# S5 outputs computed in four 32-row strips and turned back, with the input phase reordered

### What does this kernel compute?

```python
mod = silu(c) @ w_ada + b_ada                    # adaLN: sh1, sc1, gt1, sh2, sc2, gt2
x = x_sample + grid_pos_embed(rows)
hn = rmsnorm(x, norm1) * (1.0 + sc1) + sh1

def s5_direction(u, h0, a, log_dt, b, c, reverse):
    # u: tokens x 64 groups x 16; states: 64 groups x 64, complex
    dt = exp(log_dt)
    a_bar = exp(a * dt)
    b_bar = ((a_bar - 1.0) / a)[..., None] * b
    bu = einsum('blgp,gnp->blgn', u, b_bar)
    # a_bar * h0 is added to the first (or last) position
    _, hs = lax.associative_scan(_scan_combine, (a_seq, bu), reverse=reverse, axis=1)
    y = einsum('blgn,gpn->blgp', real(hs), c_re) - einsum('blgn,gpn->blgp', imag(hs), c_im)
    return y, h_fin
```

### Which lines change?

In the input phase four of the adaLN row loads are queued between the slices of x, and TensorE takes their products between the sums of squares. The copy of the window on GpSimd moves ahead of the slot tables, the table steps move between slices or behind the low halves, and ScalarE's negation moves behind the norm. In the S5 phase the outputs are made with inputs and states as the stationary operand, 32 columns for each of 4 groups, and the weights moving, so that the result has (group, chunk) as rows; ScalarE copies it out, and one transpose turns it. The kernel rows are stored in reverse order. In the DeltaNet phase the last group loads further tiles ahead.

```diff
@@ -406,9 +406,12 @@
                     sync.dma_start(x[:, k, :], K.i["x"][k * P:(k + 1) * P, :]).then_inc(s_x[k], 16)
+                    if k >= 4:
+                        n = k - 4
+                        sync.dma_start(ada_raw[:, n, :], K.i["w_ada_rows"][0, n]).then_inc(s_row[n], 16)
                     if k == 1:
                         sync.dma_start(pos_cols[:, :, :, :].rearrange("p k s c -> p k (s c)"), K.i["pos_cols"]).then_inc(s_pos_cols, 16)
-                for n in range(2 * KT):
+                for n in range(4, 2 * KT):
                     if n >= ADA_ROWS:
@@ -435,6 +438,8 @@
                 pool.memset(K.cond[:, :, :], 0.0).then_inc(s_ones, 1)
+                pool.wait_ge(s_added, KT)
+                pool.tensor_copy(K.xw[:, :, :], x[:, :, WIN0 + HALO:WIN0 + HALO + W]).then_inc(s_xw, 1)
                 pool.wait_ge(s_tri, 80)
@@ -460,8 +465,6 @@
                 pool.drain().then_inc(s_fac, 1)
-                pool.wait_ge(s_added, KT)
-                pool.tensor_copy(K.xw[:, :, :], x[:, :, WIN0 + HALO:WIN0 + HALO + W]).then_inc(s_xw, 1)
                 for k in range(1, KT, 2):
@@ -470,17 +473,22 @@
             def _(pe):
+                def rows(n):
+                    pe.wait_ge(s_row[n % ADA_ROWS], 16 * (n // ADA_ROWS + 1))
+                    at = n // KT * ADA_ROW
+                    ada_row_products(K, pe, n % KT, ada_raw[:, n % ADA_ROWS, :], mod_ps[:, at:at + ADA_ROW]).then_inc(s_row_used, 1)
+
                 pe.wait_ge(s_ones, 3)
+                pe.wait_ge(s_silu, 1)
                 for k in range(KT):
                     pe.wait_ge(s_sq, k + 1)
                     for c, (c0, cn) in enumerate(PROJ):
                         mm = pe.matmul(sums[:, c, 0:cn], K.ones[:, :], sq[:, k % 2, c0:c0 + cn], start=k == 0, stop=k == KT - 1)
                     mm.then_inc(s_sum, 1)
-                pe.wait_ge(s_silu, 1)
-                for n in range(2 * KT):
-                    pe.wait_ge(s_row[n % ADA_ROWS], 16 * (n // ADA_ROWS + 1))
-                    at = n // KT * ADA_ROW
-                    ada_row_products(K, pe, n % KT, ada_raw[:, n % ADA_ROWS, :], mod_ps[:, at:at + ADA_ROW]).then_inc(s_row_used, 1)
+                    if k >= 4:
+                        rows(k - 4)
+                for n in range(4, 2 * KT):
+                    rows(n)
                 pe.wait_ge(s_row_sum, 1)
@@ -528,10 +536,6 @@
                     act.activation(sq[:, k % 2, :], x[:, k, :], ACT.Square).then_inc(s_sq, 1)
-                    if k == 5:
-                        act.wait_ge(s_a8, 1)
-                        am = field("a8_minus_im")[:, :, :, 1:]
-                        act.activation(am, am, ACT.Copy, scale=-1.0).then_inc(s_a8, 1)
                 act.wait_ge(s_ba, 16)
@@ -539,6 +543,9 @@
                 act.activation(rstd[:, :], rstd[:, :], ACT.Exp, scale=-0.5).then_inc(s_r, 1)
+                act.wait_ge(s_a8, 1)
+                am = field("a8_minus_im")[:, :, :, 1:]
+                act.activation(am, am, ACT.Copy, scale=-1.0).then_inc(s_a8, 1)
                 act.wait_ge(s_mul, 1)
@@ -703,22 +710,16 @@
 
+                    if k == 0:
+                        first_powers()
                     if k == 1:
-                        first_powers()
-                        further("pa_re", "pa_im", 1, 1)
-                        further("pa_re", "pa_im", 2, 2)
+                        further("cos", "sin", 1, 1)
+                        further("cos", "sin", 2, 2)
                     if k == 2:
-                        further("pa_re", "pa_im", 4, 4)
-                        further("cos", "sin", 1, 1)
-                    if k == 3:
-                        further("cos", "sin", 2, 2)
                         further("cos", "sin", 4, 4)
-                    if k == 5:
+                    if k == KT - 1:
                         further("cos", "sin", 8, 8)
                         chunk_powers()
-                    if k == KT - 1:
-                        further("cos", "sin", 16, 8)
-                        input_factors()
 
@@ -757,6 +758,10 @@
                     low(k)
+                for n, m in ((1, 1), (2, 2), (4, 4)):
+                    further("pa_re", "pa_im", n, m)
+                further("cos", "sin", 16, 8)
+                input_factors()
 
@@ -982,7 +987,7 @@
                             sync.dma_start(s0[:, d, :, :], K.i["state_delta"][d, PAIR * g:PAIR * g + PAIR].rearrange("h k v -> k h v")).then_inc(s.state_in, 16)
-                    last = max(c[2] for c in plans[g + 1].chunks) + RAW
+                    last = max(c[2] for c in plans[g + 1].chunks) + RAW + (PAIRS if g == HEADS - 1 else 0)
                     while q <= min(last, len(K.tiles) - 1):
...
@@ -1663,17 +1669,21 @@
         decay = f("scan_decay", [P, DG, POS5])
-        pq, psw, h = f("pq", [P, 2, DG, NCW]), f("p_swapped", [P, DG, NCW]), f("h_block", [P, DG, NCW])
+        pq, psw = f("pq", [P, 2, DG, NCW]), f("p_swapped", [P, DG, NCW])
+        h_padded, y_rows = f("h_block", [P, DG * NCW + PAD]), f("y_rows", [P, P])
+        h = h_padded[:, 0:DG * NCW].rearrange("p (n c) -> p n c", c=NCW)
         fin, h0 = f("s5_first", [P, 2, G_S5]), f("h0", [P, 2, G_S5])
         tab = f("s5_records", [P, T_RING, 2, RECORD])
         ada_raw = f("ada_raw_2", [P, ADA_RAW, KT, P])
         bank = K.ps("s5_banks", [P, 8, 512], st)
         x = bank[:, 0:GB, 0:2 * X5].rearrange("p g (d c) -> p d g c", d=2)
         turned = bank[:, 5:7, :].rearrange("p b (g c) -> p (b g) c", c=P)
-        y_ps = bank[:, 7, 0:GB * NCW].rearrange("p (n c) -> p n c", c=NCW)
+        y_rows_ps = bank[:, 7, 0:P]
+        y_ps = bank[:, 7, P:2 * P].rearrange("p (n c) -> p n c", c=32)[:, :, 0:NCW]
         rows_ps = bank[:, 4, 0:KS * P_S5]
-        mod_ps = bank[:, 7, GB * NCW:GB * NCW + N_ADA]
+        mod_ps = bank[:, 7, 2 * P:2 * P + N_ADA]
         s_t = [K.sem(f"s5_t_{i}") for i in range(T_RING)]
+        s_yt, s_ytc = K.sem("s5_y_rows"), K.sem("s5_y_rows_copied")
         s_h0, s_gate = K.sem("s5_h0_in"), K.sem("gate_read")
...
@@ -1824,7 +1834,7 @@
                     if b >= CC_RING:
-                        pool.wait_ge(s_y, b - CC_RING + 1)
+                        pool.wait_ge(s_yt, b - CC_RING + 1)
                     if b:
...
@@ -1899,15 +1910,19 @@
                     pe.wait_ge(s_h, b + 1)
-                    back = slice(None, None, -1)
-                    a = 1 + NCW + NCX
                     for g in range(GB):
-                        pe.matmul(y_ps[:, g, :], m[:, b % M_RING, g, :], u[:, b % U_RING, g, a:a + NCW][:, back], start=True, stop=False, skip_group_check=True)
-                        for d in range(2):
+                        taps = m[:, b % M_RING, g, :].rearrange("p (t c) -> p t c", c=P_S5)[:, ::-1, :]
+                        pe.matmul(y_rows_ps[32 * g:32 * g + 32, :], u[:, b % U_RING, g, X_WIN[0]:X_WIN[0] + 32], taps, start=True, stop=False, skip_group_check=True)
+                    for d in range(2):
+                        for g in range(GB):
                             n = d * GB + g
-                            order = back if d else slice(None)
-                            mm = pe.matmul(y_ps[:, g, :], flat(late(b, n)), h[:, n, order], start=False, stop=d == 1, skip_group_check=True)
-                    mm.then_inc(s_y, 1)
+                            mm = pe.matmul(y_rows_ps[32 * g:32 * g + 32, :], h_padded[:, n * NCW:n * NCW + 32], flat(late(b, n)), start=False, stop=d == 1, skip_group_check=True)
+                    mm.then_inc(s_yt, 1)
+
+                def turn_outputs(b):
+
+                    pe.wait_ge(s_ytc, b + 1)
+                    pe.transpose(bank[:, 7, P:2 * P], y_rows[:, :], K.ident[:, :]).then_inc(s_y, 1)
 
@@ -1938,7 +1953,10 @@
                         turn_weights(b + 2)
+                    if b:
+                        turn_outputs(b - 1)
                 outputs(NB - 1)
+                turn_outputs(NB - 1)
 
@@ -1953,12 +1971,19 @@
                         act.wait_ge(s_kj, b)
-                    act.activation(ks[:, :, :].rearrange("p k c -> p (k c)"), rows_ps, ACT.Copy).then_inc(s_ks, 1)
+                    act.activation(ks[:, :, :], rows_ps.rearrange("p (k c) -> p k c", c=P_S5)[:, ::-1, :], ACT.Copy).then_inc(s_ks, 1)
 
                 def swap(dst, src, sign=-1.0):
 
                     act.activation(dst[0:64], src[64:P], ACT.Copy, scale=-sign)
                     return act.activation(dst[64:P], src[0:64], ACT.Copy, scale=sign)
+
+                def output_rows(b):
+
+                    act.wait_ge(s_yt, b + 1)
+                    if b:
+                        act.wait_ge(s_y, b)
+                    act.activation(y_rows[:, :], y_rows_ps, ACT.Copy).then_inc(s_ytc, 1)
 
@@ -2009,10 +2034,13 @@
                         signs(b + 2)
+                    if b:
+                        output_rows(b - 1)
                     act.wait_ge(s_edge, b + 1)
                     swap(edge_swapped[:, :], edge[:, :, 1]).then_inc(s_esw, 1)
```

(12 more changed lines are left out.)

### Where does the old version spend its time?

One profiled execution on the slowest core, in us unless ns is written; L12 is line 12 of the kernel. 1 busy time (PEld: TensorE's weight loads), 2 busy tenths in 40 slices (PEclk: granted clock), 3 DMA queues, 4 the chain that ended last, 5 costly groups with the idle time before them and its releaser, 6 DMA issues. The chain is left out here.

```text
span 1449.4 us, 30991 instructions; the slowest of 8 cores (1430.3 to 1449.4 us)
## 1 busy us (share of the span) xinstructions
PE 1109.9 (77%) x10810; PEld 916.2 (63%) x10810; DVE 893.0 (62%) x1980; ACT 583.0 (40%) x1258; POOL 456.2 (31%) x546
## 2 busy tenths in 40 slices
PE   3523988878878788879998778577778777689997
PEld 1202675557556665657666568476667776679997
DVE  5854767465765667575324236788878825566764
ACT  3233364334633263436433233222232306456653
POOL 1534224032222305131414154566777500000000
PEclk8755999699988998889999978655555558879999
DMA  8370130002010111012322277334445217847774
GB/s 247 86 272 12 63 95 17 17 15 88 1 31 16 37 52 31 16 30 59 67 68 52 44 202 232 111 99 121 115 122 142 80 48 192 293 161 228 258 245 152
DMA packets 91112, 152.83 MB, mean 105 GB/s; under 512 B 24400, under 2 KB 60640, under 8 KB 90832
## 3 DMA queue, kind: packets, MB, share of 16 engines
q1 hardware_dynamic: 73408, 144.20, 33.0%
q10 hardware_dynamic: 16896, 5.24, 1.7%
q0 software_dynamic: 656, 1.42, 0.7%
HBM read 136.91 MB, written 13.93 MB: 104 GB/s over the span
## 5 line engine op out<-in xcount | busy, mean ns | idle before, releaser
L284 PE MATMUL bank<-hn,w_pair 128*128 128x396 bf16 (+5 forms) x2112 | 366.4, 324 | 12.9 <-DVE k_ch L1466 6.4
L284 PEld LDWEIGHTS bank<-hn,w_pair 128*128 128x128 bf16 x2112 | 207.5, 103 | 120.2 <-issue 33.3
L269 DVE TENSOR_TENSOR w_pair<-w_raw,w_pair 128x1024 bf16<-128x1024 f32 (+1 forms) x113 | 141.8, 1255 | 114.8 <-ACT w_pair L260 112.2
L260 ACT ACTIVATE w_pair<-w_raw 128x1024 bf16<-128x1024 f32 x156 | 162.9, 1048 | 113.3 <-PE bank L284 24.6
L269 POOL TENSOR_TENSOR w_pair<-w_raw,w_pair 128x1024 bf16<-128x1024 f32 x43 | 93.5, 2175 | 308.9 <-ACT w_pair L260 308.1
L1887 PE MATMUL s_banks<-u_block,w 128*128 128x137 f32 x256 | 58.4, 415 | 67.5 <-ACT w L1949 65.4
L1887 PEld LDWEIGHTS s_banks<-u_block,w 128*128 128x128 f32 x256 | 54.7, 310 | 72.8 <-issue 72.8
L284 PE MATMUL tail_bank<-hn,w_pair 128*128 128x192 bf16 x1056 | 91.0, 249 | 4.1 <-DVE hn L2334 3.5
L284 PEld LDWEIGHTS tail_bank<-hn,w_pair 128*128 128x128 bf16 x1056 | 87.9, 99 | 7.4 <-issue 7.1
L1466 DVE SCALAR_TENSOR_TENSOR k_ch<-bank,conv_w_t,k_ch 128x128 f32<-128x128 f32 (+1 forms) x256 | 76.4, 353 | 18.5 <-ACT k_ch L1297 12.4
L1466 DVE SCALAR_TENSOR_TENSOR v_ch<-bank,conv_w_t,v_ch 128x128 f32<-128x128 f32 (+1 forms) x256 | 76.9, 353 | 13.1 <-ACT v_ch L1297 6.0
(11 more groups left out here) (388 smaller groups left out, 2343.5 us busy)
## 6 DMA issues: line engine op xcount, KB each, us to landing
w_raw<-in_w_gu SPq DMA_DIRECT2D x44, 512.0 KB, 4.9
w_raw<-in_w_qkvz SPq DMA_DIRECT2D x32, 512.0 KB, 4.1
ada_raw<-in_w_ada SPq DMA_DIRECT2D x24, 512.0 KB, 3.8
ada_raw<-in_w_ada_rows SPq DMA_DIRECT2D x16, 512.0 KB, 6.8
w_raw<-in_w_down SPq DMA_DIRECT2D x16, 512.0 KB, 4.8
u_block<-scratch_u SPq DMA_DIRECT2D x16, 320.0 KB, 4.1
x_t<-in_x SPq DMA_DIRECT2D x8, 560.0 KB, 17.9
scratch_u<-k_ch ACTq DMA_DIRECT2D x16, 272.0 KB, 3.6
```

Of the source, the lines that this page charges most:

```text
L260: act.activation(K.w_pair[:, q % PAIRS, 0, 0:kt, :], K.w_raw[:, q % RAW, 0:kt, :], ACT.Copy).then_inc(K.w_high, 1)
L269: eng.tensor_tensor(K.w_pair[:, q % PAIRS, 1, 0:kt, :], K.w_raw[:, q % RAW, 0:kt, :], K.w_pair[:, q % PAIRS, 0, 0:kt, :], ALU.subtract).th ...
L284: mm = pe.matmul(out, K.w_pair[:, q % PAIRS, w, k, :], x(a, k), start=begin and i == 0, stop=end and i == n - 1)
```

### How long did it take before?

| | |
|---|---|
| time, median of 3 runs | 1451.44 us (1446.74 to 1458.48) |
| profiled execution | 1451.18 us, span 1449.4 us on its slowest core |
| PE, DVE, ACT, POOL busy | 77%, 62%, 40%, 31% of the span |
| 0 to 108 us (input): PE, DVE busy; granted clock | 40.1, 72.3 us; 0.73 |
| 915 to 1050 us (S5): PE, DVE, ACT, POOL busy; clock | 91.5, 108.1, 36.5, 95.4 us; 0.59 |
| 1050 to 1190 us (S5): PE, DVE, ACT, POOL busy; clock | 108.6, 97.9, 36.4, 73.6 us; 0.57 |
| 1190 to 1449 us (tail): PE busy; clock | 218.1 us; 0.92 |
| S5 waits, 915 to 1190 us: ACT for edge, slot sums, pq (DVE) | 77.1, 52.2, 42.6 us |
| PE for the weight copy (ACT) | 65.4 us |
| DVE for the y store; for y; before h | 22.6, 14.7, 10.0 us |
| one block's outputs, 24 matmul records of PE | 4.1 us |
| one block's kernel rows, 16 records of PE into four strips | 1.08 us |

### What happened to the run time?

Run time went up by 3.6%.

The changed kernel takes 1503.7 us (median of 4 runs, 1495.93 to 1513.77) against 1454.96 us for the kernel before, timed beside it: a ratio of 1.036, with a 95% interval of 1.031 to 1.041. It is 3.6% slower. In some runs of these kernels the cores of one die show a lower granted clock and the run is longer; the ratios and intervals in this text leave such runs out, while the medians take in every run.

The account below looks back on a forecast made before the run. It took adaLN to bound the input phase and a new loop through TensorE's outputs to pace S5 blocks. 1451 - 13 (input) + 25 (loop) - 3 (last block) gave 1460 us; it took 1458, range 1434 to 1484.

Parts of the forecast that it names:

- the new loop: S5 blocks: row copy ahead of the edge swap waits for TensorE; 19.3 to 21 us a block, about 25 us over 14 periods.
- gt to the weight copy done: S5 block: from VectorE's products of the chunk inputs (g_tmp) to ScalarE's finished weight copy, 2.7 us.
- chunk inputs with their gap: S5 block: TensorE makes the next chunk inputs, idle gap included, 3.9 us.
- modulation products: S5 block: TensorE's modulation columns, 1.84 times 1.2 us a block.
- outputs in strips: S5 block: TensorE's twelve output matmuls in strips, 1.6 us instead of about 4.1 us.
- row copy, swap and hand-offs: S5 block: ScalarE's copy of the previous block's output rows, its swap and the handoffs, 0.7 us.
- edge swap to the next context products: S5 block: from ScalarE's swap of the slot-state sum entering the window to the next context products, 2.7 to 4 us.
- these to gt again: S5 block: from the context products to VectorE's next products of the chunk inputs (g_tmp), 5.5 to 6 us.
- The deduction: S5 loop: up to 1 us a block taken off the sum because the weights are turned earlier.
- The input phase: Before DeltaNet: modulation about 25 us earlier, but table steps of 12 to 14 us intervene, leaving 13 us gained.
- The last block: End of the S5 stage: the last block ends 3 us sooner.
- strongest rival: S5: loop does not bind, VectorE's 25 us of output waits vanish with input gain, 1413 us; chance of over 1% faster 0.25.

### Why was the prediction wrong?

The prediction was 1458 us, with a range to 1484, and called no change about as likely as slower. The kernel took 1503.7 us. The mechanism it named as the risk is the main cause; its size was taken too small.

**Main cause.** ScalarE's copy of the output rows of block b-1 stands in its queue ahead of the edge swap of block b and waits for TensorE. VectorE cannot start the scan before it has the swapped edge, and the scan leads to the next block's products, so this closes a loop through all three engines: 20.7 us a block against 17.0, 54.8 us over fifteen periods on core 1, 55.9 us on the average of five cores. With the copy moved behind the last swap of the block's turn and all else kept, the period was 16.6 us and the time 1435.2 us. With only a wait for the outputs added at that place in the kernel before, the period was 23.3 us and the time 1545.4 us. Nothing else in the change needs to be called on for the loss: it goes with the copy's place and comes with the wait alone.

**The step that failed: the size of the loop.** The prediction expected the new loop to add 1.5 to 2 us a block to 17.5 us, 25 us over fourteen periods. Over the same fourteen (all but the first) it added 3.8 us a block on core 1, 17.4 to 21.2 us, which is 53.7 us; the first period adds 1.1. Its sum of the loop's terms, 19.3 to 21 us, was nearly right at its upper end; it then took off up to 1 us because the weights would be turned earlier, and went by 19 to 19.5. These are its terms, with the turn of core 1 from 1077.0 us (gt of one block ready) to 1098.5 us (gt of the next), and with the mean of the fourteen turns:

| term | predicted us | that turn us | mean of 14 us |
|---|---|---|---|
| gt to the weight copy done | 2.7, less up to 1 | 2.4 | 2.4 |
| chunk inputs with their gap | 3.9 | 4.0 | 4.0 |
| modulation products | 2.2 | 1.9 | 2.7 |
| outputs in strips | 1.6 | 0.9 | 1.1 |
| row copy, swap and hand-offs (measured to the swap's start) | 0.7 | 0.5 | 0.8 |
| edge swap to the next context products | 2.7 to 4 | 5.0 | 4.6 |
| these to gt again | 5.5 to 6 | 6.8 | 5.7 |

Two things were mis-sized. The deduction gave 0.3 us rather than 1, and the stretch from the edge swap to the context products took 4.6 us, above its whole range of 2.7 to 4; before the change its mean was 3.2. TensorE's three terms together came out as predicted (7.8 against 7.7 us), but unevenly. In four of the fourteen turns TensorE stood at the lower of its two clock levels, 1.2 GHz: from 1061.2 to 1064.8 us the granted clock was 0.50 of full speed and one modulation column took 3.3 us, from 1083.4 to 1085.4 us, in the next turn, it was 0.94 and the column took 1.9. In both turns TensorE had been idle, for 11.0 and 10.5 us, and had then made its chunk inputs at 0.50. The strips took 1.5 us at the lower level and 0.9 at the higher.

The stretch behind the edge swap holds VectorE's scan and its two products for pq. Their rows before and in the changed kernel (count; shortest/median/longest ns; first to last start):

```profile
L2107 DVE TENSOR_TENSOR_SCAN g_scan<-scan_decay,g_in x16: 574/576/1272, 911.5 to 1170.7; 128x200 f32<-128x200 f32 x16
...
L2110 DVE TENSOR_TENSOR pq<-g_scan,s_records x32: 350/359/1320, 912.2 to 1171.7; 128x192 f32<-128x192 f32 x32
```

```profile
L2138 DVE TENSOR_TENSOR_SCAN g_scan<-scan_decay,g_in x16: 574/1376/1433, 914.7 to 1232.0; 128x200 f32<-128x200 f32 x16
...
L2141 DVE TENSOR_TENSOR pq<-g_scan,s_records x32: 351/1053/1319, 915.4 to 1233.1; 128x192 f32<-128x192 f32 x32
```

In the turn of the table GpSimd starts its output weights (cc, 2.56 us for the first two) at 1087.76 us, just before VectorE starts the scan at 1087.97. Twelve of the sixteen scans took 1.2 us or more in the changed kernel and three before, and each of them stood beside a GpSimd product. With the copy moved, the medians are 576 and 360 ns again. With only the wait added to the kernel before, they are 1385 and 1053 ns, so this goes with the loop and not with the strips: the loop brings the two engines into step at this place. The means grew less than the medians, from 0.74 to 1.17 us for the scan and from 0.62 to 0.98 us for each product, 1.1 us a block in all. And VectorE as a whole did not become slower: over the fifteen periods it was busy for 209.0 us before and 208.2 us after, because its products for the input weights (wt_re), outside this stretch, took 22.6 us instead of 35.2. The collisions with GpSimd moved to where the loop waits for them. The Trainium skill (SBUF — State Buffer, "Who interferes with whom") says that a VectorE instruction with two SBUF inputs contends with a GpSimd instruction that reads SBUF; the scan and the pq products read two SBUF tiles, and the trace agrees. The context products, which read one of their inputs from PSUM, kept their 0.61 us in every trace.

**The input phase: right direction, too large a share kept.** The modulation was expected about 25 us earlier and came 22.5 us earlier. Of that 13 us were to be left behind the table steps; 5.7 us were. The table steps, put at 12 to 14 us, held VectorE until 116.9 us, some 19 us from 98 us on; the first three, of 64 elements each, took 6.97 us beside GpSimd's low halves. And none of those 5.7 us showed in the time: with the input part and the further loads alone the ratio to the kernel before was 1.0025 (0.9987 to 1.0063). At the first swap of gt the changed kernel was 2.3 us ahead on the average of five cores, where 13 were expected: a second miss, of some 11 us, in the same direction as the first.

**The last block.** Expected 3 us sooner, it came 7.5 us sooner on core 1, measured from the last swap of gt.

**The other side.** The prediction's strongest rival, 1413 us, had the loop not bind, and 25 us of VectorE's waits for outputs go together with the input gain. With the copy moved the loop indeed does not bind, and the kernel took 1435.2 us. On core 1 VectorE then waited 9.2 us for outputs against 17.8 before, nearly all of it behind the last swap of gt, and 20.0 us for the store of y against 25.8.

**What the strips are worth.** Against the input part alone (1.0025), the kernel with strips and a moved copy (0.987) is about 1.6% faster; the strips and what comes with them in the S5 phase were not taken apart. The Trainium skill (TensorEngine Tiling (Array Packing), "When to Use Tiling") names this very form, the stationary and moving operands swapped and the columns tiled by four, for a right-hand free dimension of 32; here it is 24 columns, padded to 32. The trace agrees for TensorE's time: the twelve matmuls of a block took about 4.1 us before and 0.9 to 1.5 us in strips. In the kernel's time the form paid with its extra copy at the end of ScalarE's turn, and cost 3.6% with the copy ahead of the edge swap.

### What carries over to other kernels?

When a change adds an instruction to an engine's queue, look at what stands behind it and what it waits for. A copy of 0.28 us in each block cost 55 us in all because the edge swap behind it was the link that VectorE waited for, and because TensorE's part had until then been beside the loop. Close the loop on paper with all its terms before believing in a saving of busy time, take the durations from the rows in which a neighbouring engine is at work, compare the new period with the old one over the same blocks, and put a consumer of late results at the end of the queue's turn.

### What was not expected of the hardware?

That a change of order alone would make some of VectorE's instructions longer and others shorter, with the sum kept: 209.0 and 208.2 us busy over the fifteen periods. The scan of 200 columns takes 574 ns with GpSimd idle, about 1250 ns beside its input-weight products (wt_im) in the kernel before, and about 1380 ns beside its output-weight products (cc) in the changed one; the pq product takes 350 to 1320 ns. In the two kernels without the loop the median is the short one, in the two with it the long one. A copy of 8 columns took 168 ns in the median before (1055 ns at the longest) and 532 ns in the changed kernel (1769 ns at the longest).

TensorE's granted clock in the blocks was 0.60 to 0.63 in the changed kernel on core 1 and 0.59 to 0.61 before, though TensorE was busy for 129.4 us instead of 198.8 in the 277 us from 910 to 1187 (129.4 is 67.9 and 61.5, 198.8 is 94.9 and 103.9); fewer matmuls did not lower it. With only the wait added it was 0.55 to 0.57, at 167.0 us busy in 280 us, so the busy time alone does not order the three.
